# Expert-choice routing of a two-block model: first logits inside the last dense group, ranking in two halves, positions by triangle products

## What was changed

The squares and products of pieces 4 to 6 move into the last dense group, and piece 7 is multiplied straight into the row-per-token form. The affinities are laid out so that two transposes give 64 rows of 256 tokens (rows 0 to 15 and 32 to 47 are used, for the two halves of the tokens); the rounds sort the highest 64 of each half, and the 64th highest of both is the largest of the minima of one sorted list with the other read backwards. This limit goes back to all partitions; tokens above it and equal to it are marked and numbered by products with a triangle and with ones, the equal ones behind all those above. The triangle is a new input, loaded on ScalarE's queue and copied to the type of the products. The six pieces of `ring_b` are issued two at a time, after the groups `out2` 3, 5 and 7.

```diff
@@ -235,8 +235,8 @@
-ROUTE_SQUARES = {("out2", 1): [0], ("out2", 2): [1], ("out2", 3): [2], ("out2", 4): [3], ("out2", 6): [4, 5],
-                 ("out2", 7): [6, 7]}
+ROUTE_SQUARES = {("out2", 1): [0], ("out2", 2): [1], ("out2", 3): [2], ("out2", 4): [3], ("out2", 6): [4, 5, 6],
+                 ("out2", 7): [7]}
...
@@ -412,10 +412,18 @@
         iot = at("iot", [P, CAP], 207.25)
-        top8 = at("top8", [NE, 8], 193.875)
-        aw = at("aw", [NE, S], 202.5)
-        awm = at("awm", [NE, S], 194.5)
-        awc = at("awc", [NE, S], 196.5)
+        affp = at("affp", [P, 2, 2, 32], 199)
+        aw = at("aw", [64, S // 2], 199.5)
+        top = at("top", [64, CAP + 1], 200.5)
+        topb = at("topb", [32, CAP + 1], 201)
+        least = at("least", [NE, CAP + 1], 201.5)
+        thr = at("thr", [NE, 1], 201.875)
+        chosen = at("chosen", [P, 2, TT, NE], 194.5, F32R)
+        counted = at("counted", [P, 2, TT, NE], 195)
+        tri_r = at("tri_r", [P, P], 195.5, F32R)
+        ones_r = at("ones_r", [P, P], 196, F32R)
+        gsum = at("gsum", [P, NE], 196.5)
+        tri_raw = at("tri_raw", [P, P], 197)
         xe = at("xe", [P, KD, CAP], 194.5)
@@ -572,14 +580,16 @@
         s_rw = sem("router_in")
+        s_tri = sem("triangle_in")
         s_g = sem("gain_in")
-        t_pe = Steps(sem("route_pe"), ["rf", "partA", "part", "logits", "x0", "x1", "x2", "affT", "x3", "posT"])
-        t_act = Steps(sem("route_act"), [f"sq{k}" for k in range(KD)] + ["root", "exp"] + [f"x{t}" for t in range(TT)])
-        t_dve = Steps(sem("route_dve"), ["dgf", "rf", "rwg", "part", "raw", "mx", "sub", "rstd", "lg", "sum", "rec", "aff"]
-                      + [f"{a}{n}" for n in range(CAP // 8) for a in ("top", "rep")]
-                      + ["mask", "scan", "sel", "pos"])
-        t_pool = Steps(sem("route_pool"), ["zero", "zero1", "one", "sel1", "sel2", "sel3", "iota"])
+        t_pe = Steps(sem("route_pe"), ["rf", "partA", "partB", "logits", "x0", "x1", "x2", "affT", "x3", "thrT", "count"])
+        t_act = Steps(sem("route_act"), [f"sq{k}" for k in range(KD)] + ["root", "exp"] + [f"x{t}" for t in range(TT)]
+                      + ["tri", "ones"])
+        t_dve = Steps(sem("route_dve"), ["dgf", "rf", "rwg", "part", "raw", "mx", "sub", "rstd", "lg", "sum", "rec", "aff", "affk"]
+                      + [f"{a}{n}" for n in range(CAP // 8) for a in ("top", "rep")][:-1]
+                      + ["topb", "least", "thr", "gt", "eq", "gsum", "counted", "pos"])
+        t_pool = Steps(sem("route_pool"), ["zero", "zero1", "one", "sel1", "sel2", "sel3", "iota", "pad", "inf"])
         s_ring = [sem(f"ring_in{s}") for s in range(RING + EXTRA)]
@@ -714,8 +724,10 @@
             load_weights(5, RING_A)
-            stage_done(sp, "out2", 7)
-            load_weights(RING_A, RING - LATE)
+            for i, row in enumerate((2, 0, 1)):
+                stage_done(sp, "out2", 2 * i + 3)
+                load_weights(RING_A + row, RING_A + row + 1)
+                load_weights(RING_A + row + 3, RING_A + row + 4)
             sp.wait_ge(t_pe.sem, t_pe.count("x3"))
@@ -787,6 +799,9 @@
                                   allow_small_or_imprecise_dtypes=True), "iota")
+            pool.wait_ge(t_pe.sem, t_pe.count("logits"))
+            t_pool.done(pool.memset(affp[:, :, :, NE:32], 0.0), "pad")
+            t_pool.done(pool.memset(top[:, 0:1], BIG), "inf")
             for t in range(2):
@@ -1160,12 +1175,17 @@
             act.wait_ge(t_dve.sem, t_dve.count("raw"))
+            act.dma_start(tri_raw[:, :], tri_in[:, :]).then_inc(s_tri, 16)
             t_act.done(act.activation(esm[:, 4:8], lraw[:, :, NE], ACT.Sqrt, bias=eps[:, :], scale=1 / D), "root")
...
                 t_act.done(act.activation(x2[:, t, :].rearrange("p (d c) -> p d c", d=2), ps[:, b:b + 2, :], ACT.Copy), f"x{t}")
+
+            act.wait_ge(s_tri, 16)
+            t_act.done(act.activation(tri_r[:, :], tri_raw[:, :], ACT.Copy), "tri")
+            t_act.done(act.activation(ones_r[:, :], ones[:, :], ACT.Copy), "ones")
@@ -1349,6 +1369,9 @@
                                                           in1=rf[:, :], op0=ALU.mult, op1=ALU.mult), f"x{i}")
+                    if i == KD - 1:
+                        dve.wait_ge(t_pe.sem, t_pe.count("partB"))
+                        t_dve.done(dve.tensor_copy(lpart[:, :], ps[:, 2, :]), "part")
                     group_done(dve, gr)
@@ -1815,8 +1838,6 @@
-            dve.wait_ge(t_pe.sem, t_pe.count("part"))
-            link(t_dve, dve.tensor_copy(lpart[:, :], ps[:, 2, :]), "part")
             dve.wait_ge(t_pe.sem, t_pe.count("logits"))
@@ -1828,19 +1849,30 @@
             link(t_dve, dve.reciprocal(esm[:, 28:32], esm[:, 24:28]), "rec")
-            link(t_dve, mul(aff[:, :, :], lg[:, :, :], per_token(28)), "aff")
+            dve.wait_ge(t_pool.sem, t_pool.count("inf"))
+            t_dve.done(mul(affp[:, :, :, 0:NE].rearrange("p n h e -> p h n e"), lg[:, :, :].rearrange("p (h n) e -> p h n e", n=2),
+                           esm[:, 28:32].rearrange("p (h n) -> p h n", n=2).unsqueeze(3).to_broadcast([P, 2, 2, NE])), "aff")
+            t_dve.done(mul(aff[:, :, :], lg[:, :, :], per_token(28)), "affk")
             dve.wait_ge(t_pe.sem, t_pe.count("affT"))
             for n in range(CAP // 8):
-                values = aw[:, :] if n else ps[0:NE, 2, :]
-                link(t_dve, dve.max(top8[:, :], values), f"top{n}")
-                link(t_dve, dve.match_replace(aw[:, :], top8[:, :], values, -1.0), f"rep{n}")
-            dve.wait_ge(t_pe.sem, t_pe.count("x3"))
-            link(t_dve, dve.tensor_scalar(awm[:, :], aw[:, :], 0.0, None, ALU.is_lt), "mask")
-            link(t_dve, dve.tensor_tensor_scan(awc[:, :], ones[0:NE, 0:1].to_broadcast([NE, S]), awm[:, :], 0.0, ALU.mult,
-                                               ALU.add), "scan")
-            link(t_dve, mul(awc[:, :], awc[:, :], awm[:, :]), "sel")
-            dve.wait_ge(t_pe.sem, t_pe.count("posT"))
-            link(t_dve, dve.tensor_copy(pos[:, :, :], ps[:, 3, 0:TT * NE].rearrange("p (t e) -> p t e", e=NE)), "pos")
+                values = aw[:, :] if n else ps[0:64, 2, 0:S // 2]
+                eight = top[:, 1 + 8 * n:9 + 8 * n]
+                link(t_dve, dve.max(eight, values), f"top{n}")
+                if n + 1 < CAP // 8:
+                    link(t_dve, dve.match_replace(aw[:, :], eight, values, -1.0), f"rep{n}")
+            link(t_dve, dve.tensor_copy(topb[:, :], top[32:64, :]), "topb")
+            link(t_dve, dve.tensor_tensor(least[:, :], top[0:NE, :], topb[0:NE, ::-1], ALU.min), "least")
+            link(t_dve, dve.tensor_reduce(thr[:, :], least[:, :], AX, ALU.max), "thr")
+            dve.wait_ge(t_pe.sem, t_pe.count("thrT"))
+            limit = ps[:, 3, 0:NE].unsqueeze(1).to_broadcast([P, TT, NE])
+            t_dve.done(dve.tensor_tensor(chosen[:, 0, :, :], aff[:, :, :], limit, ALU.is_gt), "gt")
+            t_dve.done(dve.tensor_tensor(chosen[:, 1, :, :], aff[:, :, :], limit, ALU.is_equal), "eq")
+            dve.wait_ge(t_dve.sem, t_dve.count("gt"))
+            t_dve.done(dve.tensor_reduce(gsum[:, :], chosen[:, 0, :, :].bitcast(F32).rearrange("p t e -> p e t"), AX, ALU.add), "gsum")
+            dve.wait_ge(t_pe.sem, t_pe.count("count"))
+            link(t_dve, mul(counted[:, :, :, :], chosen[:, :, :, :].bitcast(F32), ps[:, 2, 0:2 * TT * NE].rearrange(
+                "p (a t e) -> p a t e", a=2, e=NE)), "counted")
+            link(t_dve, dve.tensor_tensor(pos[:, :, :], counted[:, 0, :, :], counted[:, 1, :, :], ALU.add), "pos")
             dve.wait_ge(t_pool.sem, t_pool.count("iota"))
@@ -2001,6 +2033,8 @@
                         pe.wait_ge(mb_dve.sem, mb_dve.count(f"lo{k}"))
+                    elif (name, i, k) == ("out2", KD - 1, 5):
+                        logits_part(range(4, KD - 1), "partB")
                     for m, (lt, rt) in enumerate(((d_hi, hi), (d_hi, lo), (d_lo, hi))):
@@ -2248,16 +2282,16 @@
-            def logits_part(first):
-                for k in range(first, first + 4):
+            def logits_part(rows, name):
+                for k in rows:
                     read_done(pe, "out2", k)
-                    pe.matmul(ps[32 * (k % 4):32 * (k % 4) + 32, 2, :], rwg[:, k, :], xT[:, k, :], start=first == 0,
+                    pe.matmul(ps[32 * (k % 4):32 * (k % 4) + 32, 2, :], rwg[:, k, :], xT[:, k, :], start=k < 4,
                               stop=False, skip_group_check=True)
-                for k in range(first, first + 4):
+                for k in rows:
                     pe.wait_ge(t_act.sem, t_act.count(f"sq{k}"))
                     mm = pe.matmul(ps[32 * (k % 4):32 * (k % 4) + 32, 2, :], one16[:, :], rsq[:, k % 4, :], start=False,
-                                   stop=first == 4, skip_group_check=True)
-                t_pe.done(mm, "part" if first else "partA")
+                                   stop=k > 2, skip_group_check=True)
+                t_pe.done(mm, name)
```

(41 more changed lines are left out.)

## The program it belongs to

```python
def rms_norm_2(x, g):
    xf = x.astype(jnp.float32)
    xf = xf * lax.rsqrt(jnp.mean(xf * xf, axis=-1, keepdims=True) + EPS)
    return (xf * g.astype(jnp.float32)).astype(x.dtype)

def expert_choice_ffn(h, w_router, w_gate, w_up, w_down):
    B, S, _ = h.shape                                   # 1, 512, 1024
    cap = EC_CAPACITY * S // N_EXPERTS                  # 64
    aff = jax.nn.softmax(jnp.einsum('bsd,de->bse', h, w_router).astype(jnp.float32), axis=-1)
    g, idx = lax.top_k(aff.transpose(0, 2, 1), cap)
    bidx = jnp.arange(B)[:, None, None]
    xe = h[bidx, idx]
    hid = (jax.nn.silu(jnp.einsum('becd,edf->becf', xe, w_gate))
           * jnp.einsum('becd,edf->becf', xe, w_up))    # w_gate, w_up: 16 x 1024 x 2048
    ye = jnp.einsum('becf,efd->becd', hid, w_down) * g[..., None].astype(h.dtype)
    return jnp.zeros_like(h).at[bidx, idx].add(ye)

# in second_block: x = x + (gated branches) @ w_out; h2 = rms_norm_2(x, norm_ffn_g)
#                  x = x + expert_choice_ffn(h2, ...); return rms_norm_2(x, norm_f_g)
```

## Where the time went without the edit

| | before |
|---|---|
| time, median of 3 | 2005.89 us (2005.17 to 2006.4) |
| the profiled execution: time, span | 2005.86 us, 2003.7 us |
| granted TensorE clock, mean | 0.985 |
| TensorE busy | 1896.9 us (95%) |
| VectorE busy | 731.0 us (36%) |
| ScalarE busy | 516.6 us (26%) |
| GpSimd busy | 69.5 us (3%) |
| HBM read | 499.32 MB, 251 GB/s over the span |
| chain that ended last | TensorE 65%, DMA 21%, issue 7%, VectorE 3%, ScalarE 3% |

### One profiled run, no edit

One profiled execution on the slowest core, in us unless ns is written; L12 is line 12 of the kernel. 1 busy time (PEld: TensorE's weight loads), 2 busy tenths in 40 slices (PEclk: granted clock), 3 DMA queues, 4 the chain that ended last, 5 costly groups with the idle time before them and its releaser, 6 DMA issues.

```text
span 2003.7 us, 20609 instructions
## 1 busy us (share of the span) xinstructions
PE 1896.9 (95%) x8724; PEld 1149.4 (57%) x8724; DVE 731.0 (36%) x1193; ACT 516.6 (26%) x817; POOL 69.5 (3%) x60
## 2 busy tenths in 40 slices
PE   8999999999999999999996999999898998999998
PEld 6788888888887788866874333333333333333332
DVE  6544444333456665776354111111111110111112
ACT  5444322222344343367532000000000000000002
POOL 2000000000013001100020000000000000000000
PEclk9999999999999999999998999999999999999999
DMA  5221323222323223111276999999999999999996
GB/s 186 85 84 63 116 98 102 95 95 95 109 84 105 74 105 129 55 62 53 99 313 272 391 432 433 433 432 433 434 431 432 433 431 434 432 432 433 431 430 293
DMA packets 48602, 504.84 MB, mean 252 GB/s; under 512 B 6336, under 2 KB 7232, under 8 KB 30336
## 3 DMA queue, kind: packets, MB, share of 16 engines
q1 hardware_dynamic: 47792, 502.49, 61.3%
q10 hardware_dynamic: 720, 1.06, 0.1%
HBM read 499.32 MB, written 4.19 MB: 251 GB/s over the span
## 4 chain that ended last, share of the span: by engine, by line
PE 65%; DMA 21%; issue 7%; DVE 3%; ACT 3%; POOL 0%; ACTq 0%; DVEq 0%; POOLq 0%
PE ps L2005 34%; DMA ring_a<-in_experts_in 19%; PE ps L2343 11%; PE ps L2354 6%; PE ps L1948 4%; PE ps L2304 3%; DMA ring_b<-in_experts_in 2%; PE ps L2326 1%; PE ps L2378 1%; PE ps L2365 1%; DVE d_lo L1221 1%; POOL gbl L778 0%; ACT hidT L1181 0%; PE ps L2125 0%; PE ps L2108 0%
## 5 line engine op out<-in xcount | busy, mean ns | idle before, releaser
L2343 PE MATMUL ps<-ring_a,xe 128*64 128x512 f32 x1504 | 345.7, 613 | 40.9 <-DMA ring_a<-in_experts_in 40.0
L2343 PEld LDWEIGHTS ps<-ring_a,xe 128*64 128x64 f32 x1504 | 109.9, 141 | 271.6 <-issue 229.3
L1221 DVE TENSOR_TENSOR d_lo<-d_raw,d_hi 128x1024 fp32r<-128x1024 f32 x166 | 208.0, 1262 | 122.9 <-ACT d_hi L805 122.4
L2005 PE MATMUL ps<-n_hi,d_hi 128*128 128x512 f32 x448 | 176.1, 393 | 1.5 <-DVE d_lo L1221 0.8
L2005 PE MATMUL ps<-n_hi,d_lo 128*128 128x512 f32 x448 | 174.4, 389 | 0.0
L2005 PE MATMUL ps<-n_lo,d_hi 128*128 128x512 f32 x448 | 174.4, 389 | 0.0
L1441 DVE TENSOR_TENSOR hid<-hid,ps 128x512 f32<-128x512 f32 x32 | 20.6, 683 | 416.2 <-PE ps L2343 416.2
L805 ACT ACTIVATE d_hi<-d_raw 128x1024 fp32r<-128x1024 f32 x166 | 170.7, 1049 | 6.3 <-DMA d_raw<-in_tiles_in 5.8
L1865 DVE TENSOR_TENSOR acc<-acc,ps 128x1024 f32<-128x1024 f32 x56 | 64.6, 1215 | 248.7 <-PE ps L2326 248.7
L2354 PE MATMUL ps<-ring_a,hidT 128*64 128x512 f32 x672 | 150.1, 595 | 5.2 <-ACT hidT L1181 3.5
L2343 PE MATMUL ps<-ring_b,xe 128*64 128x512 f32 x544 | 123.1, 600 | 4.1 <-DMA ring_b<-in_experts_in 4.0
(11 more groups left out here) (467 smaller groups left out, 2704.8 us busy)
## 6 DMA issues: line engine op xcount, KB each, us to landing
ring_a<-in_experts_in SPq DMA_DIRECT2D x56, 4096.0 KB, 42.7
ring_b<-in_experts_in SPq DMA_DIRECT2D x28, 3072.0 KB, 43.0
d_raw<-in_tiles_in SPq DMA_DIRECT2D x166, 512.0 KB, 3.2
ring_a<-in_experts_in SPq DMA_DIRECT2D x15, 2048.0 KB, 15.5
ring_a<-in_experts_in SPq DMA_DIRECT2D x26, 1024.0 KB, 11.3
ring_b<-in_experts_in SPq DMA_DIRECT2D x6, 2048.0 KB, 31.8
ring_b<-in_experts_in SPq DMA_DIRECT2D x6, 1024.0 KB, 11.2
x_in<-in_xT_in SPq DMA_DIRECT2D x4, 512.0 KB, 6.9
```

Source lines behind the costliest of these rows:

```text
L1221: dve.tensor_tensor(d_lo[:, n % SLOTS, :, :], d_raw[:, n % SLOTS, :, :], d_hi[:, n % SLOTS, :, :].bitcast(F32), ALU.subtract).then_inc(t_l ...
L2005: mm = pe.matmul(bank, lt[:, n, gr.k0 + k, :], rt[:, k, :], start=k == 0 and m == 0, stop=k == gr.nk - 1 and m == 2)
L2343: mm = pe.matmul(ps[half * CAP:(half + 1) * CAP, 2 * m + q, :], xe[:, k, :], slot(e, n)[:, (2 * q + half) * S:(2 * q + half + 1) * S], sta ...
```

## A guess before measuring

The weight stream was taken to pace the experts, with the routing as the path before them. Gains of 4.7 us (ranking) and 0.6 us (logits), about 5.3 us, perhaps a few tenths more, gave 2000.4 us, range 1998.4 to 2002.2 us.

## On the chip

The edit hardly moved the run time (-0.16%).

The changed kernel takes 2003.22 us (median of 20 runs, 2001.57 to 2004.51) against 2006.47 us for the kernel before (2004.87 to 2007.9), a ratio of 0.9984 with a 95% interval of [0.9978, 0.999]: faster by 3.25 us, about 0.16%.

The account below looks back on a forecast made before the run.

Parts of the forecast that it names:

- What bounds the kernel: Experts paced by the weight stream, which stands still some 8 us until the routing ends; an earlier first gate/up product gains fully.
- everything behind the first gate/up product: From the first gate/up product to the end: length unchanged, 900.9 us of the 2003.7 us span.
- The ranking: Eight rounds of maximum and replace, on 256 elements instead of 512: from 11.9 to 7.2 us, 4.7 us less.
- Between the logits and the first maximum: From the copy of the logits to the ranking's first maximum: the prediction gave this stretch no term of its own.
- The logits: Ahead of the ranking: partial logits' copy leaves the path, eight late products go partly into the last dense group; 0.6 us gained.
- From the ranking to the positions: Seven or eight small VectorE operations and two trips to TensorE: estimated 3.3 us against 3.4, no gain.
- The gather: TensorE, at a reduced clock after waiting 14 us before the gather, waits less long: perhaps a few tenths of a us gained.
- The strongest way to the other side: Triangle's load lands only when the ring is full: positions some 4 us later, about 2010 us; chance of any slowdown 0.04.
- Filling the ring early: Weight buffers filled earlier: worth nothing by itself, but makes sure the ring is full by the new start.

## Review

### Why the prediction was wrong in size

**The main cause.** The forecast was 2000.4 us, 5.5 us less than the 2005.89 us that three runs of the kernel before had given. The change takes 4.7 us out of the ranking; a new delay of 1.65 us on the path gives a third of them back: the load of the square root's table on ScalarE, which the issue of the triangle's load has pushed behind ScalarE's wait for the logits. The forecast had no term for it. With the triangle's load alone moved behind the exponential the kernel took 2001.04 us against 2006.03 us before, 5.0 us less, where the changed kernel as it stands brings 3.25 us (2003.22 against 2006.47). A further 0.6 us of the miss is the starting point: 20 runs of the kernel before gave 2006.47 us.

**What bounds the kernel: right in the main.** The forecast was that the experts are paced by the weight stream, which stands still until the routing ends, so that a shorter routing is gained in full. The stream ran at 432 GB/s before and 433 after between 1300 and 1600 us. Over six kernels, with the routing's length from the trace (first product of the last eight dense groups to the first gate/up product) and the time against the median of the kernel before from the same call:

| kernel | routing, us | against before | time against before, us |
|---|---|---|---|
| before | 74.88 | | |
| changed | 71.15 | -3.73 | -3.25 |
| changed, triangle's load behind the exponential | 68.93 | -5.95 | -4.99 |
| changed, second ring part issued as before | 71.54 | -3.34 | -3.18 |
| changed, router's products behind the last group | 71.90 | -2.98 | -2.97 |
| changed, every maximum three times | 78.80 | +3.92 | +3.74 |

The time follows the routing, shorter or longer, by 0.84 to 1.00 of its shift; the shortfall, 1 us or less, is within what the medians are uncertain by, and each routing is that of one execution. That everything behind the first gate/up product keeps its length, forecast at 900.9 us, is therefore not shown to a few tenths: the five other profiled executions took 901.6 to 904.6 us from there to the end, none of them less, and 1.7 us of it in two of them is a fall of the clock in the last expert. A small loss behind the routing stays open.

**The ranking: right.** For eight rounds on 256 elements instead of 512 the forecast was 4.7 us less, and the trace shows 4.70 (11.94 to 7.24 us). With every maximum taken three times the ranking grew by 7.27 us and the time by 6.55 us (2009.77 against 2003.22), so what is taken out of it or put in does reach the time. A maximum over 256 elements in 64 rows took 0.42 us, where 0.41 had been read from another operation of that length.

**Between the logits and the first maximum: the step that failed.** The forecast had no term for this stretch, and so held it to be unchanged, though the change puts a new instruction on ScalarE there; it grew from 3.76 to 5.14 us. In the kernel before, the first instruction behind ScalarE's wait for the logits is the square root, and its table was loaded ahead of that wait, at 1070.58 us, while ScalarE was idle. In the changed kernel the first instruction is the triangle's load; the wait holds that one, the table load comes behind it at 1073.48 us, and the square root begins 1.98 us after the copy of the logits started instead of 0.33. Of these 1.65 us, 0.27 came back between the start of the transposes and the first maximum (0.71 to 0.44 us), with two transposes instead of four. With the triangle's load moved, the stretch took 3.49 us, and the time was 2.2 us shorter. The Trainium skill, in "ScalarE: Activation LUTs", section "What ACT_TABLE_LOAD costs", gives about 1283 ns for such a load, and the trace agrees with 1.28 us each time; it adds a drain to 2.66 us for every switch, and there the trace differs, since from the end of the square root to the start of the exponential with the load between them 1.31 us passed (1074.45 to 1075.76 us before).

**The logits: wrong.** Forecast 0.6 us gained, by the copy of the partial logits leaving the path and eight late products going partly into the last dense group. Measured 0.16 us lost: the groups ended 2.1 us later after their start (41.19 to 43.28 us), and the stretch from there to the logits was 1.9 us shorter (4.72 to 2.79). With these products put back behind the last group the way from the groups' start to the logits was again 45.91 us and the time 2003.06 us. The chain of waits runs over TensorE on both sides of that border but for the copy of 0.70 us: the large products that moved cost 1.85 of the 2.1 us in the last group, and behind it 24 small ones (2.77 us) took the place of eight (1.09 us).

**From the ranking to the positions: mis-sized.** Forecast 3.3 us against 3.4, measured 3.75 to the first `picks`, the 0/1 matrix of the gather, against 3.40. The products with triangle and ones, from the start of the first (1086.79 us) to VectorE's reading of their sums (1088.34), took 1.55 us; TensorE had been idle for 7.1 us before the transpose ahead of them, and its granted clock was 0.50 between 1085 and 1090 us, which is 1.2 GHz. What they would take at the higher clock was not tried.

**The gather: the right sign, more than the few tenths of a microsecond forecast.** From `picks` to the first gate/up product 8.95 us against 9.87, by the gather itself: 5.62 us against 6.54. Both ran mostly at the lower clock. The gather took between 5.06 and 6.54 us in the six profiles. The forecast's reason was that TensorE waits less long before it; but with the same short ranking and the router's products put back behind the last group it took 6.53 us, no less than before. So this gain was in part luck of the execution, and the reason is not shown.

**The strongest way to the other side did not come.** The fear was that the triangle, loaded beside the megabytes of weights, would land only when the ring was full, and the positions come some 4 us later. It landed 4.4 us after its issue, at 1077.5 us, and was copied by 1080.5, 6 us before it was needed. It did harm by where its issue stood, not by when it landed. Filling the ring early changed nothing, as forecast: with the six pieces of the second ring part issued together behind the last dense group the kernel took 2002.85 us.

The sum, by the trace: forecast 4.7 + 0.6 = 5.3 us and perhaps a few tenths for the clock; measured 4.70 - 0.16 - 1.38 - 0.35 + 0.92 = 3.73 us in the routing and 3.25 us in the time. The range, from 1998.4 to 2002.2 us, had no room for a stretch that grows, and the measured 2003.22 us lie above it.

### What to carry to other kernels

Look at what a new instruction, even a small one, is put in front of. Here the issue of a small transfer, put first behind ScalarE's wait, took that wait over, and the table load that used to be done during the wait ended up behind it, for 1.65 us; issued behind the functions that are on the path it cost nothing. An issue from another engine was not tried. Where a shift is to be gained in full, look at what stands still until then (here the full ring of weights), and then sum every stretch up to that point: the ones that the change does not mean to touch as well. Moving work of the bounding engine from behind a border to ahead of it brought nothing here (45.91 and 46.07 us); such a move should be expected to pay only where the engine waits behind that border.

### What the runs showed of the hardware

In the last expert nothing waits for the weights any more, and the end is TensorE's. In two of the six profiled executions its granted clock fell to 0.50 there (1.2 GHz), after the two short waits around the turning of the hidden values, of 0.79 and 0.83 us in the changed kernel, that all six have. Until then it had been 1.00. The chain of the kernel before and of the changed kernel:

```profile
1974.15 8.80 PE ps L2365 x40
```

```profile
1971.01 10.50 PE ps L2415 x40
```

Stretches of the changed kernel in that place:

```profile
1971.00:1972.00 1.00, 0.99 (x4) 0.50 (x6) 0.00 (x0) 0.00 (x0) 0.00 (x0) 0.64 1.02 434
1972.00:1973.00 1.00, 1.00 (x4) 0.30 (x2) 0.00 (x0) 0.00 (x0) 0.00 (x0) 0.50 0.99 418
1973.00:1974.00 1.00, 1.00 (x4) 0.30 (x2) 0.00 (x0) 0.00 (x0) 0.00 (x0) 0.50 1.01 426
1974.00:1975.00 1.00, 1.00 (x6) 0.43 (x4) 0.00 (x0) 0.00 (x0) 0.00 (x0) 0.66 0.97 410
```

This costs 1.7 us (10.50 against 8.80) and is half of what the change brings, so two single executions could not have told its size: their spans differ by 1.4 us, made of 1.19 us earlier ahead of the routing, 3.73 us less in it, 1.77 us more from the first gate/up product to the last expert, and 1.75 us more from there to the end, nearly all of it this fall of the clock. The kernel with every maximum taken three times had it too (10.50 us); the other four had 8.80 us. What decides whether the clock falls there was not tried. From the first gate/up product to the last expert's first long run of products the six took between 837.0 and 839.0 us, so this part, too, differs by up to 2 us between single executions; the shortest of the six was that of the kernel before.
